# Gate diagonals, weight conversions and early stores in the first block of a hybrid decoder layer

## What was changed

The diagonals lie in `AWZ` (free of a modulation set by then) instead of `AWT`. Those of the first gate are made between two levels of the recurrence, those of the second behind the pooling windows; both were made in the third attention step. Sets 5 and 6 are multiplied after units 3 and 4 instead of 2 and 3. `refill_in(u)` converts unit u + 3 instead of u + 4, so each conversion from unit 5 on comes a unit later. The stores of units 0 and 1 are issued ahead of the load of set 5 instead of behind it.

```diff
--- before.py
+++ after.py
@@ -58,7 +58,7 @@
 G_BANKS = (4, 5, 4, 5)
 ADA_SETS = 6 * D // 512
 ADA_PRE = 4
-ADA_AFTER = {1: 4, 2: 5, 3: 6, 5: 7, 7: 8, 8: 9, 9: 10, 10: 11}
+ADA_AFTER = {1: 4, 3: 5, 4: 6, 5: 7, 7: 8, 8: 9, 9: 10, 10: 11}
 ADA_SLOT = ((0, 1), (2, 3), (4, 5), (6, 7), (0, 1), (2, 3), (8, 0), (1, 3), (8, 0), (1, 3), (7, 9), (0, 1))
 ADA_BANK = 3
 ADA_FIRST = (0, 2, 1, 3)
@@ -249,7 +249,7 @@
         AW = (quarter(XT[:, 0:2, :].rearrange("p t d -> p (t d)")), quarter(XT[:, 2:4, :].rearrange("p t d -> p (t d)")),
               AWA[:], AQ[:], quarter(ZB[:].rearrange("p a n -> p (a n)")),
               AWZ[:], AWQK[:], AWT[:], AWG[:], AWO[:])
-        DG = AWT[:].rearrange("p k (a n) -> p (k a) n", n=P)
+        DG = lambda i: AWZ[:, (i + 2) % 4, :]
         RB = lambda e: G[:, e % 4 // 2, (e % 2) * 512:(e % 2) * 512 + 512]
         ada_bank = lambda e: ADA_FIRST.index(e) if e < ADA_PRE else ADA_BANK
         ada_turn = lambda e: ADA_FIRST.index(e) if e < ADA_PRE else e
@@ -323,8 +323,6 @@
                              pool_w[0, a::2, :, :].rearrange("g c d -> c g d")).then_inc(s["params2"], 16)
             sp.wait_ge(s["ada_mm"], 1)
             load_set(4)
-            sp.wait_ge(s["ada_mm"], 3)
-            load_set(5)
             sp.sem_inc(s["out_stored"], 64)
 
             def width(u):
@@ -393,6 +391,8 @@
                     load_pair(q, w_in_d[:, :, IN_PAIRS[q] * P:IN_PAIRS[q] * P + 256])
 
                 free_raw(2)
+                sp.wait_ge(s["ada_mm"], 3)
+                load_set(5)
                 load_in(3)
                 sp.wait_ge(s["prep_tr"], KD)
                 sp.wait_ge(s["ada_mm"], 5)
@@ -591,7 +591,7 @@
             def gate_rows(i):
 
                 pe.wait_ge(s["dg_ready"], i + 1)
-                mm(ps[:, G_BANKS[i], :], ones[:], DG[:, 4 * i:4 * i + 4, :].rearrange("p a n -> p (a n)"),
+                mm(ps[:, G_BANKS[i], :], ones[:], DG(i),
                    start=True, stop=True).then_inc(s["g_mm"], 1)
 
             def one_block(b, first, last=False):
@@ -1121,7 +1121,7 @@
                 def refill_in(u):
 
                     modulation(u)
-                    refill(ub_, u + 4)
+                    refill(ub_, u + 3)
 
                 def tile_done(ph, n, t):
 
@@ -1163,9 +1163,7 @@
                 for u in range(2):
                     done(u)
                     take(u, F[:, u, :])
-                modulation(1)
-                for u in range(2):
-                    refill(ub_, u + 4)
+                refill_in(1)
                 act.wait_ge(s["acc_taken"], eb_ + 2)
 
                 if not first:
@@ -1325,6 +1323,7 @@
                 take(15, PV[:, 1, 16:])
                 att_high(7)
                 refill_in(15)
+                refill(ub_, OFF_OUT + 3)
                 for a in range(2):
                     act.wait_ge(s["hgt_tr"], b * 2 + a + 1)
                     to32(a, ps[:, 4 + a, :], VT[:, 90:91])
@@ -1510,7 +1509,7 @@
 
                 pre_(tt(GC[:, z, :], MOD[:, 24 * z + 16:24 * z + 24], VT[:, 56 + 16 * z:64 + 16 * z], ALU.mult))
                 for n in range(8):
-                    ins = ts(DG[:, 8 * z + n, :], ident[:], GC[:, z, n:n + 1], None, ALU.mult)
+                    ins = ts(DG(2 * z + n // 4)[:, n % 4 * P:n % 4 * P + P], ident[:], GC[:, z, n:n + 1], None, ALU.mult)
                     if n % 4 < 3:
                         pre_(ins)
                     else:
@@ -1703,6 +1702,10 @@
                     level_take(o)
                     if o + 1 < len(LEVELS):
                         level_sub(o + 1)
+                        if first and o + 2 == len(LEVELS):
+                            dve.wait_ge(s["mod_read"], 2)
+                            pre_(tt(MOD[:, 16:24], MOD[:, 16:24], VT[:, 16:24], ALU.add))
+                            diagonals(0)
                         level_mul(o + 1)
 
 
@@ -1745,13 +1748,6 @@
                     masked(x_)
                     if x_ == 1:
                         V.tensor_reduce(oss[:, 0, :], T1o, axis=AX, op=ALU.add).then_inc(s["oss_ready"], 1)
-                    if first and x_ == 2:
-                        dve.wait_ge(s["oss_ready"], 1)
-                        dve.wait_ge(s["mod_read"], ADA_SETS - ADA_PRE)
-                        pre_(tt(MOD[:, 16:48], MOD[:, 16:48], VT[:, 16:48], ALU.add))
-                        diagonals(0)
-                        scale_and_shift(1)
-                        diagonals(1)
                     if x_ == 3:
                         dve.wait_ge(s["or_ready"], b + 1)
                         dve.wait_ge(s["hgo_taken"], b * 2 + 2)
@@ -1764,6 +1760,11 @@
                 for a in range(2):
                     split(a, a)
                 window_ends(1, *window_pairs(1))
+                if first:
+                    dve.wait_ge(s["mod_read"], ADA_SETS - ADA_PRE)
+                    pre_(tt(MOD[:, 24:48], MOD[:, 24:48], VT[:, 24:48], ALU.add))
+                    diagonals(1)
+                    scale_and_shift(1)
                 step(ts(corr[:].rearrange("p a n -> p (a n)"), ones[:, 0:32], 1.0, None, ALU.mult))
                 step(ts(PVc[:], PV[:, :, BT:BT + 16], 1.0, None, ALU.mult))
                 n_pre = pre_.n
```

## What the kernel has to compute

```python
c_act = jax.nn.silu(c)
mod = c_act @ w_ada[l] + b_ada[l]                     # w_ada: 1024 x 6144
sh1, sc1, gt1, sh2, sc2, gt2 = jnp.split(mod[:, None, :], 6, axis=-1)
h = rms_norm(x, g_pre_mix[l]) * (1.0 + sc1) + sh1
hq, hf, hi, hgate, pv, aq, ak, av = jnp.split(h @ w_in[l], IN_SPLITS, axis=-1)
o_a = hgrn2_mixer(hq, hf, hi, hgate, lb_all[l], hg_norm[l])
o_b = pool_mixer(pv, pool_w[l], pool_scale[l])
o_c = sink_swa_attention(aq, ak, av, attn_sinks[l])
mix = jnp.concatenate([o_a, o_b, o_c], axis=-1) @ w_out[l]
x = x + gt1 * rms_norm(mix, g_post_mix[l])
h = rms_norm(x, g_pre_ffn[l]) * (1.0 + sc2) + sh2
y = conv_ffn(h, w_up[l], conv_w[l], conv_b[l], w_down[l])
x = x + gt2 * rms_norm(y, g_post_ffn[l])
```

## Baseline

| what | value |
|---|---|
| time, median of 3 runs | 2268.02 us (2267.77 to 2268.28) |
| the profiled execution | 2271.4 us, span 2269.4 us |
| busy share of PE, DVE, ACT, POOL | 98%, 53%, 33%, 10% |
| DMA share in each 10 us from 10 to 120 us | 1.03 to 1.07 |
| PE's waits in 40 to 150 us | 3.1 us for ACT's copy of a modulation row, 0.7 us for a load |
| PE's waits in 150 to 200 us | 2.2 us for DVE `ATT`, 1.6 us for ACT `SM`, 0.2 us for ACT `PV` |
| TensorE clock in 183 to 186 and 186 to 190 us | 0.71 and 0.79 |
| the 16 gate diagonals on DVE (L1513) | median 286 ns each, from 175.4 to 180.5 us |
| DVE busy in 170 to 180 and 180 to 190 us | 9.30 and 9.58 us of 10 |
| DVE busy in 120 to 130 and 130 to 140 us | 3.29 and 3.10 us of 10 |
| PE's attention products (L753, L859, L872) after 270 us | no idle time before them |

### One profiled run, no edit

How to read it: one execution, slowest core, us unless ns; L and a number is a source line. 1 busy time by engine, 2 the same in 40 slices (tenths; PEclk the granted TensorE clock), 3 DMA queues, 4 the chain that set the end, 5 groups by cost and what they waited for, 6 DMA issues and landing times.

```text
span 2269.4 us, 35088 instructions
## 1 busy us (share of the span) xinstructions
PE 2216.1 (98%) x12571; PEld 1782.5 (79%) x12571; DVE 1207.2 (53%) x2105; ACT 749.9 (33%) x1521; POOL 226.7 (10%) x148
## 2 busy tenths in 40 slices
PE   6999999999999999999999999999999999999998
PEld 3676788888887778888888778888888877888886
DVE  3557583866766464152555745334355665515344
ACT  3554533342355242112134532113024444212012
POOL 2322245444300000000000000000000000000000
PEclk9999999999999999999999999999999999999999
DMA  9965498888563546555564345655546344555554
GB/s 356 387 226 202 168 356 290 288 300 283 212 253 113 186 165 224 197 191 191 188 217 166 117 163 192 234 189 199 186 165 244 130 156 160 189 200 186 199 189 148
DMA packets 114437, 476.90 MB, mean 210 GB/s; under 512 B 7935, under 2 KB 38921, under 8 KB 69257
## 3 DMA queue, kind: packets, MB, share of 16 engines
q1 hardware_dynamic: 114313, 475.24, 57.9%
HBM read 372.45 MB, written 102.76 MB: 209 GB/s over the span
## 4 chain that ended last, share of the span: by engine, by line
PE 89%; DVE 5%; DMA 2%; ACT 1%; issue 1%; SPq 1%; DVEq 0%; POOL 0%; POOLq 0%; ACTq 0%
PE ps L611 19%; PE ps L613 18%; PE ps L612 18%; PE ps L636 8%; PE ps L638 8%; PE ps L637 8%; PE ps L753 1%; PE ps L872 1%; PE ps L713 1%; DMA split_w<-wt 1%; PE ps L674 1%; DMA raw<-in_w_in_dram 1%; PE ps L859 1%; PE ps L685 1%; PE ps L564 0%
## 5 line engine op out<-in xcount | busy, mean ns | idle before, releaser
L611 PE MATMUL ps<-hTh,wt 128*128 128x512 f32 x1920 | 759.2, 395 | 6.7 <-DVE hTl L1572 4.2
L612 PE MATMUL ps<-hTl,wt 128*128 128x512 f32 x1920 | 749.0, 390 | 0.0
L613 PE MATMUL ps<-hTh,wt 128*128 128x512 f32 x1920 | 748.9, 390 | 0.0
L611 PEld LDWEIGHTS ps<-hTh,wt 128*128 128x128 f32 x1920 | 361.4, 188 | 99.9 <-issue 26.7
L613 PEld LDWEIGHTS ps<-hTh,wt 128*128 128x128 f32 x1920 | 361.3, 188 | 76.4
L612 PEld LDWEIGHTS ps<-hTl,wt 128*128 128x128 f32 x1920 | 361.5, 188 | 72.0
L1825 DVE TENSOR_SCALAR cv<-ub,CW 128x512 f32<-128x512 f32 x176 | 98.7, 561 | 464.6 <-ACT ub L1391 449.8
L1391 ACT ACTIVATE ub<-ps 128x512 f32<-128x512 f32 x176 | 105.4, 599 | 685.1 <-PE ps L613 685.1
L636 PE MATMUL ps<-wt,pTh 128*128 128x512 f32 x692 | 270.2, 390 | 0.0
L638 PE MATMUL ps<-wt,pTh 128*128 128x512 f32 x692 | 269.3, 389 | 0.0
L637 PE MATMUL ps<-wt,pTl 128*128 128x512 f32 x692 | 269.2, 389 | 0.0
(11 more groups left out here) (263 smaller groups left out, 2147.1 us busy)
## 6 DMA issues: line engine op xcount, KB each, us to landing
wt<-split_w SPq DMA_DIRECT2D x264, 1024.0 KB, 4.8
split_w<-wt SPq DMA_DIRECT2D x88, 1024.0 KB, 7.0
raw<-in_w_up_dram SPq DMA_DIRECT2D x22, 1024.0 KB, 9.6
XT<-in_w_ada_dram SPq DMA_DIRECT2D x10, 1024.0 KB, 11.3
XN<-in_x_dram SPq DMA_DIRECT2D x4, 2048.0 KB, 11.0
raw<-in_w_in_dram SPq DMA_DIRECT2D x8, 1024.0 KB, 14.7
XR<-in_x_dram SPq DMA_DIRECT2D x4, 2048.0 KB, 10.4
raw<-in_w_down_dram SPq DMA_DIRECT2D x8, 1024.0 KB, 9.2
```

What stands on the lines that cost most here:

```text
L611: mm(ps[:, bank, :], w, hTh[:, k, :], start=(k == 0), stop=False)
L612: mm(ps[:, bank, :], w, hTl[:, k, :], start=False, stop=False)
L613: ins = mm(ps[:, bank, :], wl[:, slot, k, :], hTh[:, k, :], start=False, stop=(k == KD - 1))
```

## Forecast, written ahead of the run

The prediction took TensorE (98% busy) to bound the kernel, with DMA saturated at the start. It summed 1.5 us won at the start and 5 us in attention to 6.5 us, giving 2261.5 us, range 2256 to 2266 us.

## Measured

Change in run time: +0.53%.

The changed kernel takes 2278.93 us (median of 5 runs, 2276.66 to 2281.51), the kernel before 2267.77 us beside it (2265.26 to 2268.28). The ratio is 1.0053, 95% interval 1.0042 to 1.0064: slower by some 11 us. The profiled execution of the changed kernel took 2281.51 us, the longest of the five, with a span of 2279.5 us against 2269.4 us before. The profiled execution of the kernel before, at 2271.4 us, is 3.6 us over its median, so a difference between traces and one between medians need not be the same.

A forecast was written before the change was run, and what follows sets the result against it.

The forecast's parts named there:

- the sum: Whole kernel: 1.5 us won at the start plus 5 us in attention, 6.5 us in all, to 2261.5 us.
- TensorE would wait for set 7 and keep 1.5 us of the start: First block's start: of 6.5 us lost, 1.5 us won, as TensorE waits at about 81 us for both set 7 halves.
- The first wait, 3.13 us for a modulation row, would go: First block's start: TensorE's 3.13 us wait for ScalarE's late copy of set 5's row should go.
- Attention would win 5 us: First block's attention: moving sixteen diagonals off busy VectorE removes TensorE waits of 1.59, 1.19, 0.97 us and lowered clock; 5 us.
- The prediction's way to end slower: Set 7's wait costs more, late conversion holds an output unit, attention keeps half its waits: 2273 us; slower by over 0.2%: 0.06.

## Looking back

### Why the prediction was wrong

The forecast was 2261.5 us; the kernel took 2278.93 us, where the kernel before took 2267.77 us. The main cause is the later weight conversions: with them alone taken back out of the changed kernel it took 2264.26 us, 14.7 us less, and added alone to the kernel before they made 2286.76 us of 2267.89 us. Most of the loss comes through the order of SyncE's queue. The store of a pair of units and the next raw load wait for the low part that GpSimd makes behind ScalarE's conversion, and the later sets of modulation weights stand behind them. With set 9 moved ahead of one such store, the conversions still late, the kernel took 2269.77 us. With the conversions from unit 16 on put back it took 2276.14 us. The two are 9.2 and 2.8 us of the 14.7 us; the rest was not taken apart.

- **The late conversions had no cost in the sum: the step that failed.** The prediction counted them only as a help, which takes a wait out of ScalarE's way at the start, and put nothing for what waits behind ScalarE. It saw that the transfers bound the stage and worked out with care when set 7 would land; but it took the order and times of the later issues as given. In the changed kernel the low part of unit 9 was done at 102.5 us, not at 95.8 us, and SyncE stood still until then. The DMA share fell to 0.35 at 100 to 105 us, and TensorE waited 5.08 and 0.42 us for set 9 at 117 us, with 12.7 us at half clock from there on.
- **TensorE would wait for set 7 and keep 1.5 us of the start: near in size, in part by luck.** Its products did not wait for set 7. A wait of 1.13 us for set 6's row came first, at 78 us, since ScalarE was in the softplus of the queries, and the clock behind it was 0.65 to 83 us. Set 7 was still the limit close behind: its second half landed 11.9 us after its issue at 74.1 us, and TensorE's weight load, which runs ahead of the products, waited 0.9 us for it. In the run with set 9 moved ahead, an edit that comes later in the order, TensorE's products did wait there, for 1.24 us. TensorE was 2.0 us ahead at set 8, and 9.7 us behind at set 10.
- **The first wait, 3.13 us for a modulation row, would go.** That one went, and smaller ones stand in its place: 1.13 us in the change, 1.05 and 1.14 us with the conversions back. With the late conversions alone in the kernel before it went too, and TensorE waited 1.50 and 1.41 us for set 6 there. What the moved sets and stores bring by themselves is not settled: with them and the diagonals the kernel took 2264.26 us, with the diagonals alone 2265.07 us, and the runs overlap.
- **Attention would win 5 us.** Right in the trace. From the recurrence to the end of attention the change took 41.6 us against 46.4 us, 4.8 us less. With the diagonals alone, attention ended 5.2 us sooner in the trace; the whole kernel won 2.8 us by the medians, and 1.1 us of the difference is lost behind attention, where the second eight diagonals now stand ahead of two splits and TensorE waits 0.77 us.
- **The wait ahead of the pooling products was missing from the sum.** The prediction's way to end slower had a late conversion hold an output unit. The trace shows no wait for an output unit; two conversions and two more low parts came in front of VectorE's windows, and TensorE waited 3.76 us for these. With the conversions of units 16 to 19 put back the stretch behind attention was 5.5 us shorter in the trace, and the kernel 2.8 us faster by the medians.
- **The rest of the sum was too large as well.** Without the late conversions the change won 3.6 us by the medians (2264.26 us against 2267.89 us), where 6.5 us were forecast. Between the two traces it was 6.4 us, but the profiled execution of the kernel before was one of its slower ones.

### What to carry to other kernels

Before making a producer later, list what waits for its product, the transfers first: in a queue that issues in order, a store that waits for a conversion holds back every load behind it, also loads that have nothing to do with it. Where transfers bound a stage, look for the moment at which the new order would let the queue run dry. And when two pieces of work are pushed to the end of a stage, see which other engine shares a port with them there.

### What the runs showed of the hardware

A wait of the same length did not always bring the clock down. The wait of 3.76 us ahead of the pooling products was followed by 0.50 for 3.3 us in the change, its products took 1057 ns at the median; with set 9 moved ahead of the stores the same wait was followed by full clock, and the products took 589 ns. The waits of 1.05 and 1.14 us for modulation rows with the conversions back left the clock at 1.00, that of 1.13 us in the change was followed by 0.65 over 4.9 us. The windows of the kernel with set 9 moved ahead, and of the one with the conversions back:

```profile
213.50:217.00 3.50, 3.41 (x15) 1.84 (x16) 3.09 (x14) 1.44 (x3) 0.00 (x0) 1.00 1.05 360
```

```profile
79.50:83.00 3.50, 3.43 (x19) 3.02 (x20) 2.82 (x4) 2.33 (x6) 1.03 (x1) 1.00 1.06 401
```

So the price of a wait on TensorE lay between its length and some 2.5 times its length. The 0.65 behind the wait of 1.13 us in the change is an estimated 1.7 us more. The waits of 5.08 and 0.42 us for set 9 there came with half clock that cost an estimated 6.1 us more, while with the conversions late up to unit 15 only the clock was 0.84 over 12.3 us behind a wait of 5.12 us, some 2 us. What decides it these runs do not show.
